# The next head's keys by token move into the buffer of the keys used up; they are turned, and their rotary sum is made, a step later

## The chip, the core and the metric

The kernel runs on one core of a Trainium2 chip. The metric is the device time of one execution in microseconds (us), the median of several runs. TensorE (PE) multiplies and transposes into eight PSUM banks, VectorE (DVE) and ScalarE (ACT) work on SBUF and PSUM, GpSimd (POOL) works on SBUF and issues the gathers, and SyncE (SP) issues the other transfers from a queue written out by hand. Semaphores order the engines; each engine takes its own instructions in program order.

## What is computed

One inference step of a two-layer decoder trunk over 1024 prompt tokens and 8 sample rows that each have 1024 cached tokens:

```python
proj = rms_norm(x, norm1_g) @ w_in              # columns [pool | q | k | v]
q, k = rope(q, pos), rope(k, pos)
pool_y = pool_mixer(u, ...)                     # running means, then a small matmul
o = attend(q, k, v, lam)                        # a = softmax(q1 k1) - lam * softmax(q2 k2);  o = a @ v
x = x + concat([pool_y, rms_norm(o)]) @ w_out
x = x + conv_ffn(rms_norm(x))                   # (silu(conv(a)) * b) @ w_down
# also returned: the rotated keys k and the values v of every new token, by token
```

There are four heads to a layer, of 128 columns each. The sample rows read their past keys and values from a paged cache through a page table.

## The kernel before, in words

Activations lie with features on partitions and T = 1032 tokens (1024 prompt tokens, 8 sample rows) along the free axis. Large products run three times, with high and low parts, on 344 tokens at a time.

**Steps.** Attention goes head by head. `it` counts heads over both layers (0 to 7), and each head has eight steps `s`, one for each block of 128 query tokens. While PE does the attention of head `it`, it fills the gaps with the input projection of head `it + 1` (`take(fill, n)` issues n matmuls, line L508): first the keys (three slices of 344 tokens), then the queries, then the values. In the last head of a layer the fill is the output projection instead. So there are six heads, three to a layer, that prepare a next head, and all that is changed here happens in those six (in a first head of a layer the keys are prepared before the steps).

**Keys.** ACT copies a key slice into `k_buf[it % 2]` (`take_k`, L1407). SP then copies the buffer with its 32-row halves swapped into `rot` by four transfers (`rotate(it, 0)`, L1012), and DVE multiplies by cosine and sine and adds (`rope_k`: L1872, L1873, L1881). The last of these raises `roped`. The queries go the same way (`rotate(it, 1)`, `rope_q_parts`: L1875, L1876; `rope_q_sum`: L1881, L1894, L1895) through the same `rot`, so SP's four transfers of the queries wait until the keys' sum has read `rot`. Next in SP's queue is the load of a weight unit or chunk (`load_k`, L958, L963 or L980), and behind it the store of the keys (`store_k`, L1018).

**Keys by token.** For the output the keys are also needed with tokens on partitions. PE turns them 128 by 128 (`turn_k(it, r, b)`: r = 0 and 1, four transposes each, line L559, into bank b), ACT copies each half into `k_tok` (`take_k_tok`, L1433), and SP stores it. `k_tok` lies in the same area as `v_T`, the values by feature; so ACT's first copy of a value slice (`take_v`) waits for that store.

**The cached tokens.** For the sample rows, POOL gathers pages of the cache (`load(it, n)`, L1231): 16 for each head, each 512 KB, into four page buffers; pages 0 to 7 are keys, 8 to 15 values. PE multiplies the value pages in two halves, `sample_values(it, 0)` in step 5 and `sample_values(it, 1)` in step 6 (L663, into bank 6). The gathers of pages 12 to 15 reuse the four buffers, so POOL issues them when the first half is through; the second half waits for them. The weights of that product come from a chain of small operations of DVE, ACT and PE in steps 4 and 5: `soft_minima` (L2034), `turn_minima` (PE, L637), `soft_least` (L2039, L2041), `spread_minima` (PE, L643, L645), `soft_shift` (L2047 to L2053), an exponential on ACT (L1496), `soft_sums` (L2058), `spread_sums` (PE, L651), `soft_weights` (L2066 to L2075). Each PE part of the chain uses bank 6, as do the turned probabilities (`turn_p`, L596), the turned output (`turn_out`, L618, copied out by ACT at L1491) and half of the turned keys; PE claims a bank by waiting until its last user has freed it.

Of the kernel before, what the change touches and what calls it, by code (L numbers as in the profile page):

```python
# [151 lines left out]
def hybrid_decoder_kernel(nc, x_prompt, x_sample, cache_k, cache_v, state_pool, state_conv, page_table, w_in, pool_w,  # L152
# [3 lines left out]
    with ExitStack() as ctx:  # L156
# [46 lines left out]
        def area(at, width):  # L203
            return arena[:, at:at + width]
# [3 lines left out]
        k_buf = (area(0, T), area(3096, T))  # L208
        rot = area(4128, T)
        v_T = area(5160, T)  # L210
        k_tok = area(5160, 1024).rearrange("p (a b) -> p a b", a=QT_N)
        v_tok = area(6200, 1024).rearrange("p (a b) -> p a b", a=QT_N)
        a_T = area(7224, 1024).rearrange("p (a b) -> p a b", a=2)
        bq = area(8248, T)
# [221 lines left out]
            return rot if it % N_HEADS else rot_first  # L436

        def k_tok_of(it):
            return k_tok if it % N_HEADS else k_tok_first

        def page_landed(eng, it, n):
            eng.wait_ge(page_in[n % 4], (it * 4 + n // 4 + 1) * 16)
# [4 lines left out]
        def _(pe):  # L447
# [242 lines left out]
            for l in range(DEPTH):  # L690
# [61 lines left out]
                for h in range(N_HEADS):  # L752
# [8 lines left out]
                    for s in range(QT_N):  # L761
# [23 lines left out]
                                turn_out(it - 1, QT_N)  # L785
                        if s == 4:
                            turn_minima(it)
                        if s == 5:
                            if not final:
                                turn_k(it + 1, 0, 6)  # L790
                                turn_k(it + 1, 1, 7)
                        if s == 7 and not final:
                            small_k(it + 1)
                        if final and s == 0:
                            weigh(it, s)
                        if s == 5:
                            sample_values(it, 0)
                        take(fill, counts[s] - 2 * part)
                        if s == 4:
                            spread_minima(it)  # L800
                        if s == 6:
# [134 lines left out]
        def _(sp):  # L936
# [34 lines left out]
            def load_chunk(l, c):  # L971
                if c == 0:
                    sp.wait_ge(y_spilled, 16 * N_HEADS * (l + 1))
                if c >= N_HEADS:
                    sp.wait_ge(o_spilled[c - N_HEADS], 16 * (l + 1))
                it = l * N_HEADS + N_HEADS - 1
                if c < RAW_CHUNKS:
                    r = raw_chunk(l, c)
                    raw_taken(r)
                    sp.dma_start(chunk_buf(l, c), spill[c]).then_inc(raw_in[r % SLOTS], 16)  # L980
                else:
                    if c == RAW_CHUNKS:
                        sp.wait_ge(roped, 2 * it + 2)
                    elif c == RAW_CHUNKS + 1:
                        full(sp, ("s", it - 1, QT_N - 1, 1))
                        freed(sp, ("kt", it - 1, 1))
                    else:
                        full(sp, ("vt", it, 1))
                        full(sp, ("vs", it))
                    sp.dma_start(chunk_buf(l, c), spill[c]).then_inc(chunk_in[c - RAW_CHUNKS], 16)  # L990
# [332 lines left out]
        def _(act):  # L1323
# [84 lines left out]

            def take_k(it, t):
                l, h = it // N_HEADS, it % N_HEADS  # L1410
                raw(it, "k", U_K(h), t, k_buf[it % 2])

            def take_q(it, t):
# [6 lines left out]

            def take_v(it, t):
                l, h = it // N_HEADS, it % N_HEADS
                if t == 0:
                    act.wait_ge(k_out_s, 16 * (it + 1))
                    if h == 0:
                        act.wait_ge(d_done, (l + 1) * N_HEADS)
                raw(it, "v", U_V(h), t, v_T)

            def take_k_tok(it):
# [97 lines left out]
            for l in range(DEPTH):  # L1527
# [54 lines left out]
                for h in range(N_HEADS):  # L1582
                    it = l * N_HEADS + h
                    final = h == N_HEADS - 1
                    for s in range(QT_N):
# [31 lines left out]
                                    chunk_high(l, c)  # L1617
                            split_hi(l, U_V(h + 1))
                        if s == 5:
                            if not final:  # L1620
                                take_k_tok(it + 1)
                            take_values(it, 0)
                        if s == 7 and not final:
                            take_small_k(it + 1)
                        if final:
# [119 lines left out]
        def _(dve):  # L1745
# [342 lines left out]
            for l in range(DEPTH):  # L2088
# [19 lines left out]
                for h in range(N_HEADS):  # L2108
                    it = l * N_HEADS + h
                    final = h == N_HEADS - 1  # L2110
                    for s in range(QT_N):
# [30 lines left out]
                        if s == 4:  # L2142
                            soft_minima(it)
                            soft_least(it)
                            if not final:
                                rope_k(it + 1)
                            soft_shift(it)
                        if final:
                            for n in slices_in(s, FILL_OUT, SLICE_OUT, 1):
                                add_out(l, n)  # L2150
# [173 lines left out]
```

## Time and profile before

| | us |
|---|---|
| median of three runs (lowest, highest) | 2679.53 (2674.64, 2681.28) |
| the profiled execution | 2683.66 |
| its span, first to last instruction | 2681.7 |
| busy in it: PE / DVE / POOL / ACT | 2510.6 / 1415.7 / 792.7 / 728.1 |

The span is what the engines' records cover; the execution's own time has 2 us around it. The six heads that prepare a next one take about 82 us each; of the rest, the feed-forward parts are most. PE is the engine that is nearly always busy, so the other engines' busy time matters only where PE waits for them.

### The profile page before, as it was taken

The page shows a single profiled execution, that of the slowest core. Times are in us where ns is not written, and L with a number is a line of the kernel's source. Part 1 is how long each engine was busy: PE and PEld are TensorE (multiplying, and loading weights), DVE is VectorE, ACT ScalarE, POOL GpSimd, SP SyncE. Part 2 cuts the span into 40 slices and gives each one's busy share as a digit, 9 for nine tenths or more (in the row PEclk, how much of TensorE's full clock was granted, in tenths as well). Part 3 has the DMA queues.
Part 4 walks back from the last instruction along what each step waited for, and adds up shares of the span by engine and source line. Part 5 has one row for each costly group of instructions (what it writes and reads, how often), then busy time and mean ns, then how long its engine had stood idle before and what let it go on. Part 6 is the DMA issues. An engine that isn't in the chain of part 4 may idle for free.

```text
span 2681.7 us, 40943 instructions
## 1 busy us (share of the span) xinstructions
PE 2510.6 (94%) x16378; PEld 2358.7 (88%) x16378; DVE 1415.7 (53%) x1917; ACT 728.1 (27%) x1385; POOL 792.7 (30%) x539
## 2 busy tenths in 40 slices
PE   7988879889999999999998889898999999999996
PEld 7877768889999999999897777788999999999996
DVE  6656455364444555554575555545544455555446
ACT  4234442331111111111143343324211111111114
POOL 2166545212212212212123566531221221221210
PEclk9989989999999999999999999899999999999997
DMA  4255553111111111111123555530211011111101
GB/s 155 91 159 172 161 182 107 48 48 48 41 42 36 47 47 47 47 47 67 40 60 127 163 156 160 168 94 10 71 42 44 34 47 47 47 47 47 47 24 64
DMA packets 79041, 210.23 MB, mean 78 GB/s; under 512 B 9354, under 2 KB 30626, under 8 KB 78672
## 3 DMA queue, kind: packets, MB, share of 16 engines
q1 hardware_dynamic: 58304, 140.50, 15.8%
q0 software_dynamic: 18496, 67.58, 8.0%
q8 instruction: 69, 1.13, 0.2%
q10 hardware_dynamic: 2144, 0.79, 0.1%
q14 instruction: 28, 0.23, 0.0%
HBM read 180.83 MB, written 20.01 MB: 75 GB/s over the span
## 4 chain that ended last, share of the span: by engine, by line
PE 82%; DVE 6%; issue 4%; ACT 4%; DMA 2%; POOL 2%; ACTq 0%; SPq 0%; DVEq 0%; POOLq 0%
PE bank L845 35%; PE bank L869 19%; PE bank L508 9%; PE bank L523 5%; PE bank L607 2%; PE bank L582 2%; DMA arena<-in_cache_v,idx 1%; PE bank L663 1%; PE bank L596 1%; PE bank L686 1%; PE bank L908 1%; DVE arena L1837 1%; POOL w_lo L1195 1%; ACT arena L1462 1%; POOL arena L1231 1%
## 5 line engine op out<-in xcount | busy, mean ns | idle before, releaser
L1311 POOL TENSOR_TENSOR w_lo<-w_raw,w_hi 128x1024 fp32r<-128x1024 f32 x126 | 310.5, 2464 | 1176.5 <-ACT w_hi L1659 1176.5
L2211 DVE TENSOR_TENSOR resid<-bank,resid 128x1032 f32<-128x1032 f32 x336 | 414.2, 1233 | 97.2 <-PE bank L869 97.2
L845 PE MATMUL bank<-act_hi,w_hi 128*128 128x344 f32 x2016 | 433.4, 323 | 3.7 <-DVE arena L2185 3.7
L845 PE MATMUL bank<-act_hi,w_lo 128*128 128x344 f32 x2016 | 427.6, 320 | 0.0
L845 PE MATMUL bank<-act_lo,w_hi 128*128 128x344 f32 x2016 | 426.7, 320 | 0.0
L845 PEld LDWEIGHTS bank<-act_hi,w_hi 128*128 128x128 f32 x2016 | 336.1, 189 | 7.6 <-issue 3.9
L845 PEld LDWEIGHTS bank<-act_hi,w_lo 128*128 128x128 f32 x2016 | 340.7, 189 | 0.0
L845 PEld LDWEIGHTS bank<-act_lo,w_hi 128*128 128x128 f32 x2016 | 338.1, 188 | 0.0
L869 PE MATMUL bank<-gate_hi,w_hi 128*128 128x344 f32 x1008 | 239.1, 346 | 14.8 <-DVE gate_lo L2205 8.6
L508 PE MATMUL bank<-act_hi,w_hi 128*128 128x344 f32 x672 | 223.8, 333 | 0.0
L508 PE MATMUL bank<-act_hi,w_lo 128*128 128x344 f32 x672 | 223.1, 332 | 0.0
L508 PE MATMUL bank<-act_lo,w_hi 128*128 128x344 f32 x672 | 219.3, 326 | 0.0
L869 PE MATMUL bank<-gate_hi,w_lo 128*128 128x344 f32 x1008 | 216.1, 323 | 0.0
L869 PE MATMUL bank<-gate_lo,w_hi 128*128 128x344 f32 x1008 | 215.7, 322 | 0.0
L869 PEld LDWEIGHTS bank<-gate_hi,w_hi 128*128 128x128 f32 x1008 | 158.7, 192 | 50.2 <-DVE resid L2211 23.6
L1671 ACT ACTIVATE arena<-arena 128x1024 f32<-128x1024 f32 x44 | 46.7, 1062 | 511.8 <-DVE arena L2193 511.8
L1195 POOL TENSOR_TENSOR w_lo<-w_raw,w_hi 128x1024 fp32r<-128x1024 f32 (+1 forms) x56 | 134.4, 2401 | 171.1 <-ACT w_hi L1350 170.9
L1977 DVE TENSOR_REDUCE stat<-bank 128x1 f32<-128x128 f32 (+7 forms) x128 | 90.9, 752 | 178.2 <-PE bank L588 178.2
L869 PEld LDWEIGHTS bank<-gate_hi,w_lo 128*128 128x128 f32 x1008 | 171.9, 191 | 0.0
L869 PEld LDWEIGHTS bank<-gate_lo,w_hi 128*128 128x128 f32 x1008 | 171.4, 190 | 0.0
L2201 DVE TENSOR_TENSOR arena<-bank,arena 128x1032 f32<-128x1032 f32 x44 | 54.4, 1235 | 197.8 <-PE bank L845 197.5
L1239 POOL TENSOR_TENSOR arena<-arena 128x1024 f32<-128x1024 f32 x64 | 152.4, 2386 | 14.8 <-DMA arena<-q_rows 13.8
(238 smaller groups left out, 3955.6 us busy)
## 6 DMA issues: line engine op xcount, KB each, us to landing
w_raw<-in_w_up SPq DMA_DIRECT2D x88, 512.0 KB, 3.6
w_raw<-in_w_down SPq DMA_DIRECT2D x44, 512.0 KB, 3.4
w_raw<-in_w_in SPq DMA_DIRECT2D x32, 512.0 KB, 3.6
out<-arena SPq DMA_DIRECT2D x22, 512.0 KB, 3.3
arena<-arena SPq DMA_DIRECT2D x64, 129.0 KB, 2.6
w_raw<-in_w_out SPq DMA_DIRECT2D x16, 448.0 KB, 4.3
mix_spill<-arena SPq DMA_DIRECT2D x12, 516.0 KB, 2.9
arena<-in_x_prompt SPq DMA_DIRECT2D x8, 512.0 KB, 10.8
```

The lines of the kernel that those rows point to most:

```text
L508: ins = pe.matmul(bank[:, b, 0:TW], w_of(w, l, n, k), x[:, k, cols(t)], start=(k == 0 and m == 0), stop=(k == KC - 1 and m == 2))
L523: ins = pe.matmul(bank[:, b, 0:TW], w_of(w, l, U_O + m, c), x[:, c, cols(t)], start=(c == 0 and a == 0), stop=(c == KC - 2 and a == 2))
L582: pe.matmul(bank[:, b + n, 0:w], q[rows, i * P:(i + 1) * P], k[rows, at:at + w], start=True, stop=True)
L607: ins = pe.matmul(bank[:, b, 0:P], a_T[:, r, n * P:(n + 1) * P], v_tok[:, j, :], start=(j == 0), stop=(j == i))
L845: ins = pe.matmul(grp(u[0])[:, t, :], w_of(w, l, n, k), x[:, k, cols(t)], start=(k == 0 and n_ == 0), stop=(k == KC - 1 and n_ == 2))
L869: ins = pe.matmul(grp(u[0])[:, t, :], w_of(w, l, n, m), x[:, cols(t)], start=(n_ == 0), stop=(n_ == 2))
L1195: pool.tensor_tensor(w_lo[:, slot, 0:width], w_raw[:, r % SLOTS, 0:width], w_hi[:, slot, 0:width].bitcast(F32), ALU.subtract).then_inc(w_l ...
L1239: pool.tensor_tensor(kp, kp, q_row, ALU.mult).then_inc(k_mul, 1)
L1311: pool.tensor_tensor(w_lo[:, slot, :], w_raw[:, r % SLOTS, 0:1024], w_hi[:, slot, :].bitcast(F32), ALU.subtract).then_inc(w_lo_done, 1)
L1977: dve.tensor_reduce(stat[:, s % 2, c:c + 1], flat(b)[:, 0:width], AX_X, ALU.min).then_inc(att_bias, 1)
L2201: dve.tensor_tensor(tiles(gate), grp(u[0]), tiles(gate), ALU.mult).then_inc(fg_free[u[0]], 1)
L2211: dve.tensor_tensor(tiles(resid[:, m, :]), grp(u[0]), tiles(resid[:, m, :]), ALU.add).then_inc(fg_free[u[0]], 1)
```

## The change

The keys by token of the next head, `it + 1`, are put into `k_buf[it % 2]`, the buffer of the keys of head `it`, whose last use is PE's scores of step 7 (issued in step 6). Turning them therefore moves from step 5 to step 6, behind those scores: the first four transposes go ahead of the last fill of the step and the other four into its middle. ACT's copies move along. ACT's first copy of a value slice no longer waits for a store of keys; its first copy of a key slice (from the layer's third head on) and SP's load of a chunk into `k_buf[0]` do. On DVE the three operations of `rope_k` move from the end of step 4, ahead of `soft_shift`, to the end of step 5.

```diff
-        k_tok = area(5160, 1024).rearrange("p (a b) -> p a b", a=QT_N)
+
+        k_tok = [k[:, 0:1024].rearrange("p (a b) -> p a b", a=QT_N) for k in k_buf]
...
-            return k_tok if it % N_HEADS else k_tok_first
+            return k_tok[(it - 1) % 2] if it % N_HEADS else k_tok_first
...
-                        if s == 5:
-                            if not final:
-                                turn_k(it + 1, 0, 6)
-                                turn_k(it + 1, 1, 7)
+                        rest = counts[s] - 2 * part
+                        if s == 6 and not final:
+                            turn_k(it + 1, 0, 7)
+                            take(fill, rest // 2)
+                            rest -= rest // 2
+                            turn_k(it + 1, 1, 6)
...
-                        take(fill, counts[s] - 2 * part)
+                        take(fill, rest)
...
                         full(sp, ("s", it - 1, QT_N - 1, 1))
-                        freed(sp, ("kt", it - 1, 1))
+                        sp.wait_ge(k_out_s, 16 * (it + 1))
...
             def take_k(it, t):
                 l, h = it // N_HEADS, it % N_HEADS
+                if t == 0 and h >= 2:
+                    act.wait_ge(k_out_s, 16 * it)
...
             def take_v(it, t):
                 l, h = it // N_HEADS, it % N_HEADS
-                if t == 0:
-                    act.wait_ge(k_out_s, 16 * (it + 1))
-                    if h == 0:
-                        act.wait_ge(d_done, (l + 1) * N_HEADS)
+                if t == 0 and h == 0:
+                    act.wait_ge(d_done, (l + 1) * N_HEADS)
...
                         if s == 5:
-                            if not final:
-                                take_k_tok(it + 1)
                             take_values(it, 0)
+                        if s == 6 and not final:
+                            take_k_tok(it + 1)
...
                             soft_least(it)
-                            if not final:
-                                rope_k(it + 1)
                             soft_shift(it)
+                        if s == 5 and not final:
+                            rope_k(it + 1)
```

DVE in step 4 of the second head of layer 0, before (the lines of the changed kernel are one to three higher; L2041 ends `soft_least`, L2047 begins `soft_shift`):

```order
L2034 TENSOR_REDUCE arena<-parts_b 128x16 [waits k_reduced]
L2039 TENSOR_REDUCE arena<-bank 16x1 [waits bank6_full]
L2041 TENSOR_SCALAR arena<-con,arena 16x16 [waits bank6_free]
L1872 TENSOR_TENSOR arena<-arena,con 128x1032 [waits rotated_landed]
L1873 TENSOR_TENSOR arena<-arena,con 128x1032
L1881 TENSOR_TENSOR arena<-arena 128x1032 [waits dve_step]
L2047 COPY arena<-bank 128x16 [waits bank6_full]
```

DVE in the changed kernel, at the end of step 5 of the same head (L2078 is the last operation of `soft_weights`, L1980 the first of step 6):

```order
L2074 TENSOR_TENSOR arena<-arena,bank 128x8x9
L2076 TENSOR_TENSOR arena<-arena,bank 128x72
L2078 TENSOR_TENSOR small<-con,arena 8x8 [waits bank6_free]
L1875 TENSOR_TENSOR arena<-arena,con 128x1032 [waits rotated_landed]
L1876 TENSOR_TENSOR arena<-arena,con 128x1032
L1884 TENSOR_TENSOR arena<-arena 128x1032 [waits dve_step]
L1980 TENSOR_REDUCE stat<-bank 128x1 [waits bank2_full]
```

The three operations have left the soft chain and stand behind its end; SP's four transfers of the queries wait for the third of them, wherever it is.

PE in step 5 of that head, before (L651 is `spread_sums`, L618 `turn_out`, L559 the turned keys, L663 `sample_values`):

```order
L651 MATMUL bank<-arena,con 128x16 [waits soft_sum_done,bank6_free]
L618 MATMUL bank<-con,arena 128x128 [waits bank7_free,bank6_free]
L559 MATMUL bank<-con,arena 128x128 [waits roped,bank6_free]
L559 MATMUL bank<-con,arena 128x128 x3
L559 MATMUL bank<-con,arena 128x128 [waits bank7_free]
L559 MATMUL bank<-con,arena 128x128 x3
```

PE in the changed kernel, from the turned output of step 6 to the second half of the value pages (L619, L560, L509 and L664 are the lines that were L618, L559, L508 and L663):

```order
L619 MATMUL bank<-con,arena 128x128 [waits bank7_free,bank6_free]
L560 MATMUL bank<-con,arena 128x128 [waits roped,bank7_free]
L560 MATMUL bank<-con,arena 128x128 x3
L509 MATMUL bank<-act_hi,w_lo 128x344
L509 MATMUL bank<-act_lo,w_hi 128x344
L509 MATMUL bank<-act_hi,w_hi 128x344 [waits w_lo_done,bank0_free]
L560 MATMUL bank<-con,arena 128x128 [waits bank6_free]
L560 MATMUL bank<-con,arena 128x128 x3
L509 MATMUL bank<-act_hi,w_lo 128x344
L509 MATMUL bank<-act_lo,w_hi 128x344
L509 MATMUL bank<-act_hi,w_hi 128x344
L664 MATMUL bank<-arena 1x128 [waits page_landed2,page_landed1,page_landed3,page_landed0,bank6_free]
```

Before, those six matmuls of fill stood there without the eight transposes. SP's queue has the same transfers in the same order in both kernels; only what two of them wait for has changed.

## Rows read from the trace of the kernel before

**Rows 1.** The page, part 1: busy time and share of TensorE and its weight loads.

```profile
PE 2510.6 (94%) x16378; PEld 2358.7 (88%) x16378; DVE 1415.7 (53%) x1917; ACT 728.1 (27%) x1385; POOL 792.7 (30%) x539
```

**Rows 2.** Waits of PE, 180 to 390 us: waiter, releaser, total, times, longest.

```profile
PE bank L663 <- DMA arena<-in_cache_v,idx: 6.7, 3, 2.4
PE bank L618 <- DVE arena L2073: 5.7, 3, 2.0
...
PE bank L596 <- DVE arena L2053: 0.6, 2, 0.3
```

**Rows 3.** Waits of PE, 1490 to 1700 us, the same three heads of layer 1.

```profile
PE bank L663 <- DMA arena<-in_cache_v,idx: 6.1, 3, 2.4
...
PE bank L596 <- DVE arena L2053: 0.3, 1, 0.3
```

**Rows 4.** Timeline of PE, second head: start, duration, line, shapes, count, idle before.

```profile
273.94 0.33 PE L618 MATMUL bank<-con,arena 128*128 128x128 f32 x1 [1.86 <-DVE arena L2073]
274.73 1.25 PE L559 MATMUL bank<-con,arena 128*128 128x128 f32 x8 [0.46 <-ACT arena L1491]
276.07 3.30 PE L663 MATMUL bank<-arena 128*1 128x128 f32 x64
...
289.70 3.31 PE L663 MATMUL bank<-arena 128*1 128x128 f32 x64 [2.38 <-DMA arena<-in_cache_v,idx]
...
294.26 1.77 PE L582 MATMUL bank<-arena 64*128 64x512 f32 x8
```

**Rows 5.** Timeline of DVE, the same head, steps 4 to 6.

```profile
263.74 1.22 DVE L1872 TENSOR_TENSOR arena<-arena,con 128x1032 f32<-128x1032 f32 x1
...
273.92 0.15 DVE L2075 TENSOR_TENSOR small<-con,arena 8x8 f32<-8x8 f32 x1
283.38 1.29 DVE L1977 TENSOR_REDUCE stat<-bank 128x1 f32<-128x512 f32 x2 [9.31 <-PE bank L588]
...
285.62 1.22 DVE L1875 SCALAR_TENSOR_TENSOR arena<-arena,con 128x1032 f32<-128x1032 f32 x1
...
289.19 1.22 DVE L1881 TENSOR_TENSOR arena<-arena 128x1032 f32<-128x1032 f32 x1
```

**Rows 6.** Timeline of SP's queue, the same head: issue, and how long issuing took.

```profile
267.39 3.69 SPq L1012 DMA_DIRECT2D arena<-arena  x4
272.13 0.34 SPq L963 DMA_DIRECT2D w_raw<-in_w_out  x1
276.69 0.40 SPq L1018 DMA_DIRECT2D out<-arena  x1
```

**Rows 7.** Timeline of POOL, the same head: first gather of pages 12 to 15.

```profile
279.70 1.00 POOL L1231 DMA_INDIRECT arena<-in_cache_v,idx  x1 [7.60 <-PE bank L663]
```

**Rows 8.** Windows of one microsecond: busy by engine, then PE clock, DMA share, GB/s.

```profile
277.00:278.00 1.00, 1.00 (x28) 0.66 (x24) 0.00 (x0) 0.00 (x0) 0.00 (x0) 0.50 0.37 114
288.00:289.00 1.00, 0.00 (x0) 0.00 (x0) 0.93 (x3) 0.00 (x0) 0.00 (x0) 1.00 0.39 160
290.00:291.00 1.00, 1.00 (x28) 0.68 (x23) 0.75 (x3) 0.00 (x0) 0.00 (x0) 0.50 0.00 0
```

**Rows 9.** DMA queues, 276 to 292 us: packets, MB, packet time as share of 16 engines.

```profile
q0 software_dynamic: 576, 2.10, 40.5%
q1 hardware_dynamic: 1040, 0.52, 10.8%
```

**Rows 10.** DMA queues, 262 to 276 us: the rotation of the queries and the next load.

```profile
q1 hardware_dynamic: 336, 0.99, 26.4%
```

**Rows 11.** DMA, 298 to 308 us: four gathers beside a broadcast and a load.

```profile
DMA packets 872, 3.01 MB, mean 301 GB/s; under 512 B 110, under 2 KB 126, under 8 KB 871
```

**Rows 12.** DMA, 244 to 254 us: gathers beside a load and the keys' rotation.

```profile
DMA  0000965999949979279789999989899999994422
...
DMA packets 616, 2.09 MB, mean 209 GB/s; under 512 B 109, under 2 KB 109, under 8 KB 615
```

**Rows 13.** Timeline of PE, first head of layer 0: the second half of its value pages.

```profile
208.83 1.93 PE L663 MATMUL bank<-arena 128*1 128x128 f32 x64 [2.31 <-DMA arena<-in_cache_v,idx]
```

## Prediction, made before the changed kernel was run

> **What bounds the kernel now.** I read the page first, then the waits of PE, then the timelines of one of the six heads that prepare a next one, engine by engine, and last the DMA. PE is busy for 94% of the span [rows 1], so an edit gains or loses what it takes from or gives to PE's path, and the question is for what PE waits near the places touched. The list of waits [rows 2, 3] names three: the second half of the value pages, where PE waits for the gathers (6.7 us in three heads, 6.1 in the three of the other layer, about 2.1 a head); the turned output of step 5, held up because bank 6 is still in the hands of `soft_weights` (5.7 in three heads); and the turned probabilities, held up by `soft_shift` (0.6 in two heads of layer 0 and 0.3 in one of layer 1, so 0.3 in three of six). I follow the second head of layer 0, since the others look alike. On PE [rows 4]: turned output at 273.94, the eight transposes of the keys at 274.73 for 1.25, the first half of the pages at 276.07 for 3.30, and the second half at 289.70 after 2.38 of waiting. PE reached that last place at 287.3.
>
> **The change part by part.**
>
> *Rope on DVE.* The three operations begin at 263.74, and SP's transfers, which wait for the third, begin at 267.39 [rows 5, 6]: 3.65 us ahead of `soft_shift`. Taking them away lets `soft_shift` run up to 2 us earlier, but PE gets no more of it than the 0.3 that it waited, in three heads: what follows on DVE and ACT waits for PE's next scores. The two big waits stay: the output's is for `soft_weights`, which comes after those scores. In the new place the operations cost PE nothing, since DVE idles for 9.31 us between 274.07 and 283.38 [rows 5]. They begin at 274.07, or 0.3 earlier in the three heads, and end 3.65 later, at 277.4 in this head. If that cover were gone, the maxima of step 7 would be late by what sticks out.
>
> *Turning on PE.* The eight transposes leave the stretch ahead of the first half of the pages. That half then needs only the copy out of the turned output, for which PE waits 0.46 as it does now, and begins at the transposes' place: 276.07 less 274.73, so 1.34 earlier. The transposes come back ahead of the second half, so PE reaches that half when it did before, 287.3 or 0.3 earlier. All now hangs on when the four gathered pages have landed. If that did not move, nothing is gained; if they land 1.34 earlier, as the gathers are released by the first half [rows 7], each head gains 1.34; if they land later, each head loses that.
>
> *ACT and the stores.* The two copies of the keys go with the transposes into the wait for the pages, the store of keys with them (it was issued at 276.69 [rows 6]; it will be at about 288). ACT's dropped wait for that store held nobody up whom PE waits for. The two new waits for stores are met long before: `take_k` asks for a store of the head before, and SP's chunk follows its own store in the queue with nothing due behind it until step 7. I cost these at nothing; their cover is the idle end of step 6, and they would cost a store's landing if it were gone.
>
> *SP's queue.* This is the part that decides. The four transfers of the queries wait for the keys' sum, so they go from 267.39 to 277.4, and the load behind them, at 272.13 now, goes to about 281.5 (277.4 plus the 3.69 that issuing four took, and a little). Both now fall on the gathers of pages 12 to 15, which begin at 279.70 now [rows 7] and at about 277 to 278 in the changed kernel. In the trace of before these two transfers had the DMA engines to themselves.
>
> *What the pages then cost.* The four gathers are 2.10 MB, and take 40.5% of 16 us, 6.5 us of all 16 engines [rows 9]; they flow until about 288.4 (39% of the microsecond from 288 [rows 8]), and PE begins 1.3 later. The rotation of the queries and the load are 0.99 MB and take 26.4% of 14 us, 3.7 us [rows 10]. Together that is 3.09 MB, flowing from about 277.9 (the store issued at 276.69 is seen from the next microsecond on [rows 8]). How fast do mixed queues run? Beside a broadcast and a load, four gathers ran at 301 GB/s in all [rows 11]; beside a load and the keys' rotation, gathers ran at 209 GB/s over ten microseconds, of which the first was idle, so 232 [rows 12]. The first rate ends the flow at 288.2, the second at 291.2. My case is between: the rotation (four times 32 rows of 1032 numbers, 0.53 MB) with a little more than as much of the gathers beside it, 1.15 MB together, goes at 232, taking 5.0 us, the other 1.94 MB at 301, taking 6.4. That gives 289.3, 0.9 later than now, a mean of 271 GB/s. In the three heads without the 0.3, it is 1.2 later.
>
> The row says first that the gathers' time to land was set with the engines to themselves; going by it alone, an earlier release means earlier pages. The Trainium skill, "DMA: Bandwidth & Descriptors", section "Issuing engines are not separate DMA queues", says that transfers started by different engines end up on the same 16 DMA engines and interleave. By the first the six heads would gain 8.0 us, by the second they lose what the moved transfers take. The trace agrees with the page as far as the slower mixed rates show it.
>
> *The clock.* In this head the granted clock falls to half (1.2 GHz) at the end of the wait for the pages: it is 0.50 from 290 to 291 [rows 8], and the pages' product takes 3.31 where it takes 1.93 in the first head, whose wait of 2.31 left the clock at its full 2.4 GHz [rows 4, 13]. So a fall costs up to 1.4. Single heads differ, and four of six are like this one. A wait longer by 1 should bring the fall to the other two: 2 x 1.4 = 2.8. Where it falls already, some of the slow time moves under the longer wait: I take 0.5 a head, -2.0.
>
> *The sum.* 3 x 0.9 + 3 x 1.2 = 6.3, plus 0.8 of clock: +7 us. Bounds: the gain of all that the pages could give, -8.0 with -5.6 of clock below; above, the flow at 232 throughout (3 x 2.8 + 3 x 3.1 = 17.7, plus 2.8).
>
> The profiled execution took 2683.66, 4.1 above the median of 2679.53, so +7 means 2690.7 in that one, and 2686 in the median. 0.3% is 8 us, about what a measurement of this kernel can tell from no change.
>
> **The rivals.**
>
> *The forecast: the later transfers use up the earlier release.* Between 0 and 1.4 later for the pages; -1 to +8 us. 0.42.
>
> *The pages land earlier: faster.* It is so if the mixed traffic runs faster than 294 GB/s (3.09 MB from 277.9 to 288.4), and the full 1.34 needs 337. For it: 301 is above the break-even. Against it: the keys' rotation never ran beside gathers at that rate. At full effect, 6 x 1.34 = 8.0, and with waits of 1 us the four falls of the clock go too, 5.6: 2666 to 2671. The page named above, in "Specifications", gives about 358 GB/s as what one core gets from HBM; by that figure, an estimate, the flow would end at 286.5 and the full gain be had. No run here shows that rate held. 0.20.
>
> *The rotation slows the gathers for its whole stretch: slower.* From a mean of about 260 GB/s downward (pages 1.4 later, 8.4 us in six heads) the loss passes 8 us; at 232 it is 18 to 20. For it: the one stretch where gathers and a rotation meet gives 232, and there too the engines were busy nearly throughout. Against it: there the gathers were paced by POOL, and the load takes its share only once. 2688 to 2699. 0.33.
>
> *The queries' rotation lands too late for DVE: slower.* DVE's `rope_q_parts` runs at 285.62 and the queries' sum ends at 290.41; PE's first scores that need it come at 294.26 [rows 4, 5]. By the flow above the rotation is through at about 283, so it would have to be 6 us later than that to cost PE anything; from there each microsecond costs six. 0.05.
>
> So faster 0.20; same 0.42; slower 0.38. The range that should hold the time 8 times in 10 is 2669 to 2698: on the low side the earlier pages with half of the clock's part, on the high side the flow at 232 without all of it. The likeliest case alone is 2678 to 2688.
>
> **What would show it.** Right: in the changed kernel DVE's keys' sum ends about 277.4 on this head's clock; the first half of the pages begins 1.34 earlier; SP's four transfers are issued as the gathers begin; the DMA share stays above nine tenths until the pages have landed; PE's wait at the second half grows from 2.1 to about 3.2 a head, with half clock behind it in all six. The wait of the turned output for `soft_weights` stays at 1.9, and that of the turned probabilities for `soft_shift` is gone. Wrong: a wait for the pages that has shrunk, with the queues' megabytes through sooner, or PE waiting at the scores of the next head for the queries.

## The result, and the profile after

The changed kernel takes 2698.09 us, the median of four runs (2695.16 to 2700.31), against 2680.41 (2674.64 to 2681.78) of the kernel before on the same chip: a ratio of 1.0063, with a 95% interval of 1.0050 to 1.0076. It is slower by about 17 us. The profiled execution took 2700.31 with a span of 2698.2. In what follows, lines of the changed kernel are one to three higher than those of before (L664 is L663, L619 is L618, L570 is the first matmul of the next head's queries, L569 before).

The page, part 1, and the spans with the mean granted clock, of the changed kernel and then of the kernel before, show nearly the same work for PE [rows 1] in a longer span:

```profile
PE 2514.0 (93%) x16378; PEld 2364.7 (88%) x16378; DVE 1416.7 (53%) x1917; ACT 728.6 (27%) x1385; POOL 792.9 (29%) x539
```

```profile
core 0: 2698.2 us, clock 0.964
```

```profile
core 0: 2681.7 us, clock 0.967
```

The waits of PE in the three heads of layer 0 and then in those of layer 1 answer to [rows 2, 3] (waiter, releaser, total, times, longest):

```profile
PE bank L664 <- DMA arena<-in_cache_v,idx: 11.1, 3, 3.8
PE bank L619 <- DVE arena L2076: 5.9, 3, 2.0
...
PE bank L664 <- DMA arena<-in_cache_v,idx: 13.2, 3, 6.3
...
PE bank L619 <- DVE arena L2076: 5.8, 3, 1.9
```

The wait for the pages went from 12.8 to 24.3 us over the six heads. The one for `soft_weights` stayed, and the one of the turned probabilities for `soft_shift` is gone. The timeline of PE in the second head answers to [rows 4]:

```profile
277.02 0.33 PE L619 MATMUL bank<-con,arena 128*128 128x128 f32 x1 [1.95 <-DVE arena L2076]
277.81 2.99 PE L664 MATMUL bank<-arena 128*1 128x128 f32 x64 [0.46 <-ACT arena L1494]
...
293.94 3.59 PE L664 MATMUL bank<-arena 128*1 128x128 f32 x64 [3.76 <-DMA arena<-in_cache_v,idx]
...
302.83 0.27 PE L570 MATMUL bank<-con,arena 128*8 128x128 f32 x1 [0.69 <-ACT arena L1483]
```

DVE, SP and POOL in the same head answer to [rows 5 to 7]:

```profile
277.00 0.15 DVE L2078 TENSOR_TENSOR small<-con,arena 8x8 f32<-8x8 f32 x1
277.08 1.21 DVE L1875 TENSOR_TENSOR arena<-arena,con 128x1032 f32<-128x1032 f32 x1
...
279.48 1.23 DVE L1884 TENSOR_TENSOR arena<-arena 128x1032 f32<-128x1032 f32 x1
...
287.93 1.23 DVE L1878 SCALAR_TENSOR_TENSOR arena<-arena,con 128x1032 f32<-128x1032 f32 x1 [0.85 <-DMA arena<-arena]
...
280.74 2.41 SPq L1015 DMA_DIRECT2D arena<-arena  x4
283.19 0.58 SPq L966 DMA_DIRECT2D w_raw<-in_w_out  x1
290.40 0.40 SPq L1021 DMA_DIRECT2D out<-arena  x1
...
281.09 1.00 POOL L1234 DMA_INDIRECT arena<-in_cache_v,idx  x1 [7.44 <-PE bank L664]
```

The keys' sum ends at 280.71, and within 0.4 us the queries' rotation and the first of the four gathers are issued; the load follows. The DMA queues from 276 to 292 us (packets, MB, share of 16 engines) answer to [rows 9], and two windows show the flow in its first six microseconds and behind them:

```profile
q0 software_dynamic: 565, 2.06, 39.6%
q1 hardware_dynamic: 460, 1.05, 23.0%
```

```profile
281.00:287.00 6.00, 6.00 (x41) 5.47 (x42) 1.57 (x3) 3.05 (x8) 4.59 (x6) 0.92 0.84 203
287.00:292.70 5.70, 2.99 (x21) 2.38 (x19) 4.77 (x8) 2.86 (x9) 0.00 (x0) 0.95 1.02 378
```

Three windows of one microsecond (busy by engine, then PE clock, DMA share, GB/s) answer to [rows 8]:

```profile
290.00:291.00 1.00, 0.18 (x2) 0.00 (x0) 0.93 (x4) 0.67 (x2) 0.00 (x0) 1.00 1.01 408
...
292.00:293.00 1.00, 0.00 (x0) 0.00 (x0) 0.93 (x3) 0.00 (x0) 0.00 (x0) 0.57 1.13 348
...
298.00:299.00 1.00, 1.00 (x7) 1.00 (x6) 0.00 (x0) 0.00 (x0) 0.00 (x0) 0.51 0.00 0
```

The clock falls to half (1.2 of 2.4 GHz) inside the wait, at about 292.1, and stays there until 299.0, five microseconds into work. In the kernel before it fell at 289.2 and was back by 292.6, three microseconds into the work that began at 289.70:

```profile
289.00:290.00 1.00, 0.30 (x8) 0.27 (x12) 1.00 (x3) 0.00 (x0) 0.00 (x0) 0.59 0.01 4
...
292.00:293.00 1.00, 1.00 (x27) 0.60 (x17) 0.00 (x0) 0.00 (x0) 0.00 (x0) 0.70 0.00 0
```

Over the six heads, read in the same way, with the time at half clock taken from one-microsecond windows from 6 us ahead of the second half to 10 us behind its start:

| head | 1 | 2 | 3 | 4 | 5 | 6 | sum |
|---|---|---|---|---|---|---|---|
| wait for the pages, before | 2.31 | 2.38 | 2.02 | 2.38 | 1.49 | 2.18 | 12.8 |
| after | 3.81 | 3.76 | 3.52 | 3.91 | 6.27 | 3.06 | 24.3 |
| turned output of step 5 to second half, after less before | 1.62 | 1.16 | 0.97 | 1.08 | 3.25 | 0.45 | 8.5 |
| second half to L569 / L570, before | 6.52 | 7.90 | 8.08 | 7.87 | 6.51 | 7.88 | 44.8 |
| after | 8.95 | 8.89 | 8.13 | 8.13 | 8.88 | 8.11 | 51.1 |
| at half clock there, before | 0 | 3.42 | 3.40 | 3.40 | 0 | 3.42 | 13.6 |
| after | 6.82 | 6.84 | 3.42 | 3.42 | 6.84 | 3.42 | 30.8 |

So 8.5 us of the 16.5 by which the spans differ are later pages, and 6.3 (51.1 less 44.8) are the same work at half clock behind them. The rest, about 2, is the net of 3.4 lost between the wait for the maxima (L637) and the turned output of step 5, and some 1.8 gained elsewhere. Behind that wait, from 4 us ahead of its end to 10 behind, half clock came for 17.1 us in the six heads before and for 27.3 after, though the wait itself was the same, 2.2 to 2.5 us.

The fifth head stands out. The timelines of POOL, DVE and PE there, and three windows of one microsecond:

```profile
1599.80 1.54 POOL L1234 DMA_INDIRECT arena<-in_cache_v,idx  x1 [6.39 <-PE bank L664]
...
1599.23 1.23 DVE L1884 TENSOR_TENSOR arena<-arena 128x1032 f32<-128x1032 f32 x1
...
1614.92 3.59 PE L664 MATMUL bank<-arena 128*1 128x128 f32 x64 [6.27 <-DMA arena<-in_cache_v,idx]
```

```profile
1601.00:1602.00 1.00, 1.00 (x10) 1.00 (x8) 0.00 (x0) 0.45 (x1) 0.69 (x2) 1.00 0.42 91
1602.00:1603.00 1.00, 1.00 (x9) 0.62 (x9) 0.00 (x0) 0.37 (x2) 0.69 (x2) 1.00 1.19 107
1603.00:1604.00 1.00, 1.00 (x14) 0.88 (x11) 0.48 (x1) 0.00 (x0) 0.83 (x1) 1.00 0.46 90
```

Here the first half of the pages ran at full clock (1.93 us), so POOL came to its first gather while DVE was still in the keys' sum; the issue took 1.54 us instead of 1.00, and three microseconds of flow ran at 90 to 107 GB/s. In the text below this is called the collision: a first gather that is issued while DVE is in the keys' sum.

### The profile page after: what moved, and what is told of

It reads as the page before. It is cut to its first block, busy times and chain, and to the rows that moved or that the text cites. A ratio compares the mean times of both kernels' runs of the same rounds, so it can differ in the third digit from the quotient of the medians.

```text
span 2698.2 us, 40941 instructions
## 1 busy us (share of the span) xinstructions
PE 2514.0 (93%) x16378; PEld 2364.7 (88%) x16378; DVE 1416.7 (53%) x1917; ACT 728.6 (27%) x1385; POOL 792.9 (29%) x539
## 4 chain that ended last, share of the span: by engine, by line
PE 83%; DVE 6%; ACT 4%; issue 3%; DMA 3%; POOL 2%; ACTq 0%; SPq 0%; DVEq 0%; POOLq 0%
PE bank L848 35%; PE bank L872 19%; PE bank L509 9%; PE bank L524 5%; PE bank L608 3%; DMA arena<-in_cache_v,idx 2%; PE bank L583 2%; PE bank L664 1%; PE bank L597 1%; PE bank L687 1%; PE bank L911 1%; DVE arena L1840 1%; ACT arena L1465 1%; POOL w_lo L1198 1%; DVE act_lo L1832 1%
## 5 line engine op out<-in xcount | busy, mean ns | idle before, releaser
L509 PE MATMUL bank<-act_hi,w_hi 128*128 128x344 f32 x672 | 225.7, 336 | 0.0
L509 PE MATMUL bank<-act_hi,w_lo 128*128 128x344 f32 x672 | 225.5, 336 | 0.0
L509 PE MATMUL bank<-act_lo,w_hi 128*128 128x344 f32 x672 | 220.7, 328 | 0.0
L1980 DVE TENSOR_REDUCE stat<-bank 128x1 f32<-128x128 f32 (+7 forms) x128 | 90.9, 752 | 175.7 <-PE bank L589 175.7
```

The costliest lines, as they stand in the source:

```text
L509: ins = pe.matmul(bank[:, b, 0:TW], w_of(w, l, n, k), x[:, k, cols(t)], start=(k == 0 and m == 0), stop=(k == KC - 1 and m == 2))
L1980: dve.tensor_reduce(stat[:, s % 2, c:c + 1], flat(b)[:, 0:width], AX_X, ALU.min).then_inc(att_bias, 1)
```

## The experiments

**Theory A** says that the loss comes from the later keys' sum: it lets SP's rotation and load go only when the gathers go, so the pages are late, and PE's longer wait brings half clock. **Theory B**, the rival, says that it comes from the later turning: eight transposes, with two claims of a bank, ahead of the second half of the pages. The expectations of experiments 2 to 4 name a Theory C as well: that only DVE's work in its new place is to blame, by holding up POOL's gathers. The later sum can't be tried without the later turning, as the transposes wait for it (`roped`). The table shows all kernels. The waits are those for the pages, in the six heads. The last two columns split the times of a kernel's runs by their mean granted clock: the median of time x (1 - clock), and that of the rest, time x clock. Being two medians, they need not add up to the median time (in experiment 6 they exceed it by 4 us). Half clock inside a wait counts in the first of them too, so they are a guide and no exact account, and a step of 0.001 in the clock is 2.7 us.

| kernel | ratio to before, 95% interval | waits for the pages, six heads | by clock | rest |
|---|---|---|---|---|
| before | 1 | 2.3 2.4 2.0 2.4 1.5 2.2 | 83.1 | 2597.9 |
| changed | 1.0063 (1.0050 to 1.0076) | 3.8 3.8 3.5 3.9 6.3 3.1 | 93.1 | 2605.0 |
| 1: keys' sum back | 0.9978 (0.9966 to 0.9991) | 0.9 0.9 0.6 1.0 0.8 1.0 | 85.6 | 2589.4 |
| 2: store behind the pages | 1.0068 (1.0055 to 1.0081) | 4.1 7.5 5.8 3.8 2.8 4.5 | 94.5 | 2605.5 |
| 3: load first | 1.0011 (1.0001 to 1.0021) | 2.2 6.1 2.2 3.3 2.1 1.7 | 83.3 | 2602.9 |
| 4: both | 1.0006 (0.9995 to 1.0016) | 1.9 1.6 1.7 3.1 2.0 4.6 | 80.6 | 2602.1 |
| 5: gathers held back | 1.0066 (1.0048 to 1.0084) | 3.5 4.3 3.1 4.3 3.1 3.3 | 98.5 | 2598.8 |
| 6: PE kept busy | 1.0038 (1.0023 to 1.0053) | 0 1.2 3.1 2.6 2.2 2.7 | 80.6 | 2612.2 |
| 7: product first, on 1 | 0.9925 (0.9906 to 0.9944) | 0 0 0 0 0 0 | 74.4 | 2584.0 |
| 8: keys' sum behind `soft_shift` | 0.9990 (0.9979 to 1.0000) | 0.7 0.9 1.0 1.1 0.8 0.6 | 88.4 | 2589.6 |
| 9: product first, on before | 0.9976 (0.9964 to 0.9987) | 0.9 1.2 0.6 1.3 0.5 1.1 | 85.6 | 2588.4 |
| 10: product first, on changed | 1.0027 (1.0017 to 1.0037) | 1.9 3.0 1.7 3.2 3.4 2.7 | 92.8 | 2596.8 |

### 1. The keys' sum back in its old place

```diff
                             soft_least(it)
+                            if not final:
+                                rope_k(it + 1)
                             soft_shift(it)
-                        if s == 5 and not final:
-                            rope_k(it + 1)
```

> The changed kernel with the three rotary operations of the keys back in step 4, ahead of the soft shift; the turning stays in step 6 and the keys by token stay in the used-up buffer. Theory A (the rotation of the queries, the load behind it and the store of keys run beside the gathers of pages 12 to 15 and make them late): the rotation and the load go back ahead of the gathers, the gathers are released about 1.3 earlier than before the change, and TensorE's wait for the pages falls to about 0.8 us a head: faster than before the change by 8 to 14 us (ratio 0.995 to 0.997). Theory B (the later turning itself holds something up: banks 6 and 7, ScalarE's copies): still slower than before the change, ratio 1.002 or more.

It measured 2674.03 us, faster than both kernels. The turning stands where the change put it, so Theory B falls: with the DVE part undone, the loss is gone and a gain of 6 us stands in its place. The waits of PE, heads of layer 0 and then of layer 1, and the second half of the second head:

```profile
PE bank L664 <- DMA arena<-in_cache_v,idx: 2.3, 3, 0.9
...
PE bank L664 <- DMA arena<-in_cache_v,idx: 2.8, 3, 1.0
...
287.24 1.93 PE L664 MATMUL bank<-arena 128*1 128x128 f32 x64 [0.86 <-DMA arena<-in_cache_v,idx]
```

In five of the six heads the wait is 1.2 to 1.5 us shorter than before, about what the transposes left ahead of the first half, 1.34 (0.7 in the fifth), and all six second halves run at full clock with 6.51 to 6.52 us to the next head's queries. The column "rest" fell by 8.5, near the 8.0 that the prediction's second rival priced. The clock's column did not fall, though the second halves lost none: behind the wait for the maxima half clock now came for 6.8 us in all six heads, 41 in sum against 17.1 before, and the stretch from there to the turned output took 9.7 us more than before. Why it came there with that wait unchanged is open.

### 2. The store of the keys behind the pages

```diff
                     load_k(h + 3)
+                    full(sp, ("sv", it, 1))
                     store_k(it + 1)
```

> The changed kernel, but SP issues the store of keys only when the second half of the value pages is multiplied. Theory A: 0.52 MB leaves the stretch in which the pages land, at about 300 GB/s 1.7 us a head, 10 us in six, ratio to before the change 1.0025. Theory C (only VectorE's work in its new place is to blame, by holding up GpSimd's gathers): no change, 1.006.

The ratio, 1.0068, is that of the changed kernel. Two of its heads had the collision (waits of 7.5 and 5.8 us), against one in the changed kernel, so the ratio alone could hide a gain. But in the three heads where the gather was issued behind the sum, the second half begins 12.0 to 13.4 us behind the end of the sum, as in the changed kernel (12.2 to 13.2 in five heads). The store issued at 290.40, while the pages still flow, costs nothing that can be measured, and its share of Theory A falls.

### 3 and 4. The load ahead of the queries' rotation, alone and with the late store

```diff
                     rotate(it + 1, 0)
-                    rotate(it + 1, 1)
                     load_k(h + 3)
+                    rotate(it + 1, 1)
```

> The changed kernel with SP's load of the next unit ahead of the rotation of the queries in its queue, so that it no longer waits for the keys' sum. Theory A: 0.46 to 0.53 MB leave the stretch, 1.5 to 1.8 us a head, ratio to before the change 1.0025. Theory C: no change, 1.006.

> Both of these edits in the changed kernel: only the rotation of the queries still runs beside the gathers. Theory A: about 3.3 us a head less than with the change, 20 us in six, so 0.999 of before the change; what is then left over the version with the rotary operations back in step 4 is the rotation's own share. Theory C: no change, 1.006.

The ratios are 1.0011 and 1.0006, some 14 us below the changed kernel, and alike, so the store again costs nothing. Theory C, which expected no change, falls as the whole cause. Theory A had expected 1.0025 and 0.999, so it put the load's share too low and the store's too high; what is left in 4 over experiment 1 is 0.28%. With the load out of the flow the second half begins 11.1 to 11.5 us behind the keys' sum in four of the six heads of each, and 12.2 to 13.2 in five heads of the changed kernel. So the load is worth about 1.5 us a head in the pages, 9 in six heads at most; the other 5 and more are clock (the columns give 2.1 us to "rest" and 9.8 to the clock), and four of experiment 3's six second halves ran in 1.93. Where the first gather was issued during the keys' sum (the second head of experiment 3), the wait was 6.1 us as in the fifth head above.

### 5. The gathers held back until the keys' sum is done

```diff
                     full(pool, ("sv", it, 0))
+                    if n == 12 and it % N_HEADS < N_HEADS - 1:
+                        pool.wait_ge(roped, 2 * (it + 1) + 1)
```

> The changed kernel, with one wait more: GpSimd issues the gather of page 12 only when VectorE's sum of the next head's keys is done, in the six heads. Theory A now reads: the second half of the pages begins at the end of the keys' sum plus what four gathers, the queries' rotation and the load take together, about 13 us; where the gathers are issued during the sum they only collide with it (the gather's issue took 1.54 us instead of 1.00 in the fifth head) and come in 1.3 us later. So holding them back costs nothing: no gather issue of 1.5 us is left, the longest wait for the pages falls from 6.3 to about 4, the six waits lie between 3 and 4.5, and the time is that of the changed kernel or up to 4 us below, 2694 to 2699. The rival, that an earlier gather always helps, expects each head's pages later by what the gather is held back, 0.2 to 1 us, and the time 1 to 6 us above the changed kernel.

Holding back cost nothing: 1.0066. No issue of 1.5 us is left, and the waits lie between 3.1 and 4.3. POOL in the fifth head, and PE's waits in layer 1:

```profile
1599.47 1.00 POOL L1236 DMA_INDIRECT arena<-in_cache_v,idx  x1 [7.83 <-DVE arena L1886]
```

```profile
PE bank L664 <- DMA arena<-in_cache_v,idx: 10.7, 3, 4.3
```

In that head the second half now begins 12.2 us behind the keys' sum, and 14.5 in the changed kernel, so the collision is worth 2.3 us there. In the time that shows as little as was expected of one such head. An earlier gather doesn't help as long as it meets the sum.

### 6. Idle PE given work that nothing needs

```diff
+                        if s == 6 and not final:
+                            idle(pe, 7)
+                            for _ in range(6):
+                                pe.matmul(bank[:, 7, 0:TW], ident, cos[:, 0:TW], start=True, stop=True)
                         if s == 6:
                             sample_values(it, 1)
```

> The changed kernel, with six more matmuls of 344 columns put ahead of the second half of the pages in the six heads; they multiply constants into bank 7, and nothing reads what they write. They are work added: some 2 to 3 us a head that the wait for the pages covers. If the lost time is only the later pages, the time stays that of the changed kernel, about 2698, or goes up by a few us where a head's wait is shorter than the added work. If a good part of it is the granted clock that falls to half in the longer wait (second halves of 2.99 to 3.59 us instead of 1.93, and 8.1 to 8.9 us from there to the next head's first fill instead of 6.5), the second halves take 1.93 again in most heads, the stretch behind them 6.5 to 7, and the time falls by 6 to 14 us, to 2684 to 2692, although work was added.

With 21.8 us of work added, the time fell to 2688.72, 9 us below the changed kernel by the medians and 7 by the ratios. The added matmuls over the whole execution, and with the second half in the second head:

```profile
L807 PE MATMUL bank<-con 128*128 128x344 f32 x72 | 21.8, 452 | 0.0
```

```profile
292.96 3.63 PE L807 MATMUL bank<-con 128*128 128x344 f32 x12
297.75 1.93 PE L664 MATMUL bank<-arena 128*1 128x128 f32 x64 [1.16 <-DMA arena<-in_cache_v,idx]
...
304.27 0.27 PE L570 MATMUL bank<-con,arena 128*8 128x128 f32 x1 [0.69 <-ACT arena L1487]
```

All six second halves take 1.93 us, and the stretch from there to L570 is 6.5 in each. That stretch is 12.0 us shorter than in the changed kernel, and the way from the turned output to the second half 5.3 longer. The ratios' intervals just overlap (1.0050 and 1.0053); the clock's column, down by 12.5 where "rest" is up by 7.2, says the same as the rows. So the half clock behind the wait is a cost of its own: it was taken away with the pages as late as they were or later (13.9 to 14.7 us behind the keys' sum in the five heads that show a wait, four of which had the collision). Half clock behind the wait for the maxima fell too, from 27.3 to 13.7 us, which gave another 6 us in the profiled executions, and that part the matmuls are not shown to have caused.

### 7, 9 and 10. Useful work in that place

PE's output product of step 6 (`weigh`, 1.28 us) needs no page. It goes ahead of the second half, on top of experiment 1 (7), in the kernel before (9) and in the changed kernel (10):

```diff
+                        if s == 6 and not final:
+                            weigh(it, s)
                         if s == 6:
                             sample_values(it, 1)
...
-                        if not (final and s == 0):
+                        if not (final and s == 0) and (final or s != 6):
                             weigh(it, s)
```

> The first experiment's kernel (keys rotated on VectorE in step 4 again, keys turned in step 6), with PE's output product of step 6 put ahead of the second half of the pages in the six heads, a product that hangs on no page. The first experiment still waited 0.6 to 1.0 us a head for the pages. If the product's inputs are ready by then, the wait goes and its 5 us come back: a ratio of about 0.996 to before, 2669 to 2672. If the product itself waits for the softmax or for its bank in the new place, the wait only changes its name and the time is that of the first experiment, 2674, or above it.

> The kernel before, with PE's output product of step 6 ahead of the second half of the pages in the six heads, as in the experiment that reached 2658, but with none of the change. If that gain came from the product's place alone, the ratio here is the same, about 0.9925 (2660 to 2664). My theory says that it needs both: the kernel before waits 2.1 us a head for the pages, and the product covers 1.28 of it, so 0.8 a head stays; 6 x 1.28 = 7.7 us, and up to 5.6 us of clock in the four heads whose second halves run at half clock: 2667 to 2675, a ratio of 0.995 to 0.998.

> The changed kernel as it is, with the same product ahead of the second half of the pages in the six heads. Its waits of 3.1 to 6.3 us are longer than the product (1.28), so each head should get back the product's 1.28 and, where the clock then stays up, 1.4 to 2.4 more at the stretch behind it: 2680 to 2691, a ratio of 0.999 to 1.004, still 20 us or more above the same edit without the later rotation. If the ratio is 0.995 or less, the later rotation costs less than I hold, and the loss was only the order on PE; if it is 1.006 as without the edit, the start of the scores is what waits for the pages' traffic, whatever stands ahead of them.

Experiment 7 took 2657.84 us, 0.75% below the kernel before, and is the fastest of all; I had expected 2669 to 2672. The second head:

```profile
285.71 1.28 PE L608 MATMUL bank<-arena 128*128 128x128 f32 x10
286.92 1.93 PE L664 MATMUL bank<-arena 128*1 128x128 f32 x64
```

The wait is gone. Of the 16 us to experiment 1, 5.2 are those waits; the clock's column has 11, and in the profiled executions the stretches from the wait for the maxima to the turned output are 11.3 us shorter. The third head shows it, behind the wait for the maxima, which was 2.16 in experiment 1 and 2.15 in 7. The same five microseconds of work, first in experiment 1, then in 7:

```profile
341.96:346.96 5.00, 5.00 (x22) 4.49 (x22) 4.12 (x7) 1.04 (x4) 0.32 (x2) 0.52 0.79 255
```

```profile
340.33:345.33 5.00, 4.74 (x35) 3.79 (x34) 4.86 (x9) 1.15 (x5) 0.32 (x2) 1.00 0.79 269
```

In the six heads half clock came there for 13.6 us in experiment 7 and for 41 in 1. What decides it isn't settled, so the larger part of this gain has no shown cause.

Experiments 9 (2673.78) and 10 (2688.91) came out as expected. The product's place alone gives 0.24%, the later turning with the keys' sum left alone gives 0.22% (experiment 1), and both give 0.75%. With the later keys' sum the same edit ends at 1.0027. In its profiled execution, the slowest of its ten (2698.52), four of the six second halves still run at half clock behind waits of 2.7 to 3.4.

### 8. The keys' sum halfway, behind `soft_shift` in step 4

```diff
                             soft_shift(it)
-                        if s == 5 and not final:
-                            rope_k(it + 1)
+                            if not final:
+                                rope_k(it + 1)
```

> The changed kernel, with the three operations of the keys' sum right behind the shift of the weights' logits in step 4, so between the place of before and that of the change. Theory A (what counts is whether rotation and load are through before the gathers start) expects waits for the pages near those of the first experiment, 0.6 to 1.5 us a head, instead of 3 to 6. In exchange the chain of the sample rows' weights, which VectorE continues in step 5, may come up to 3.6 us later and PE's wait for bank 6 at the turned output with it: 1.9 becomes 2 to 5.5. Net: 2675 to 2690, below the changed kernel in any case. The rival, that the place of the turning in step 6 is what costs, expects the changed kernel's time or more.

It took 2677.97, level with the kernel before. PE's waits in layer 0, where the same two are 5.9 and 11.1 in the changed kernel:

```profile
PE bank L619 <- DVE arena L2076: 7.1, 3, 3.3
...
PE bank L664 <- DMA arena<-in_cache_v,idx: 2.6, 3, 1.0
```

The pages' wait is that of experiment 1, since rotation and load are through before the gathers, and one head of three pays 1.4 for the later `soft_weights`. What counts is when the keys' sum ends against the gathers, and 3 us of shift inside step 4 cost little.

## Why the prediction was right in its path and wrong in its size

The likeliest case, 2686 with a range of 2678 to 2688, was missed; the measured 2698.1 lies on the very edge, 2698, of the range that should hold it 8 times in 10. That it came so near is luck in part: the edge was drawn for a slower flow of the pages, and more than a third of the loss was clock. For the second head, times of after are moved back by 3.08 (277.02 less 273.94) to compare.

- **Rope on DVE: right.** The keys' sum ends at 277.6 (predicted 277.4). The 0.3 waits are gone, and the wait for `soft_weights` is unchanged.
- **Turning on PE: right.** The first half begins at 274.73, 1.34 earlier, and PE reaches the second half at 287.1 (predicted 287.3). Experiment 1 shows that this release is worth its full 8 us where nothing uses it up ("rest" fell by 8.5).
- **ACT and the stores at nothing: right** for the store (experiments 2 and 4). None of PE's waits in these heads is for a copy of a key or value slice, which ACT's moved waits would have made late.
- **SP's queue and the flow: right but for the fifth head.** The rotation is issued at 277.7 (277.4), the load at 280.1 (281.5, since issuing the rotation took 2.41 instead of 3.69), the gathers at 278.0. The second half begins at 290.9, where 290.6 was predicted. The flow's two rates were not those of the sum, 232 GB/s and then 301, but 203 and then 378 (with the store's first bytes), so that the total came so close is partly luck. The DMA share, said to stay above nine tenths, was 0.84 in the first six microseconds. In the six heads the pages' term came to 8.5, predicted 6.3: five heads have 1.06 on average against 1.05 predicted, and the fifth has 3.25. That it met DVE's keys' sum was in none of the rivals, and 2.3 of its loss are the collision (experiment 5). The Trainium skill, "DMA: Bandwidth & Descriptors", section "Issuing engines are not separate DMA queues", has transfers of different engines interleave on the same 16 DMA engines; the trace agrees: with rotation and load out of the gathers' time (experiment 1) the waits are 0.6 to 1.0 instead of 3.1 and more.
- **The clock: this step failed.** It was set at +0.8, by "some of the slow time moves under the longer wait", -2.0, and two more falls, +2.8. Behind the second halves it came to +6.3: +2.4 instead of +1.4 in each of the two heads that had no half clock there, and +1.5 in all in the four from which 2.0 was to come off. The longer wait did not take half clock under itself: in three heads it lasted 6.8 us instead of 0 or 3.4 and ran on into the work, and in the other three it came only when PE had begun again. No run shows the term of -2.0. By the split of all runs' times, the later pages and all else ("rest") make +7.1 against 6.3 predicted, and the clock +10.0 against 0.8. Experiment 6 shows it as a cost by itself. The half clock behind the wait for the maxima (27.3 us against 17.1) had not been priced at all.
- **The rivals.** The third rival's time, 2688 to 2699, is what came, but not its mechanism at its size: the pages came 1.1 later in five heads, not 1.4 and more, and more than a third of the loss is clock (6.3 of 16.5 by the rows, over half by the columns). The second, earlier pages, is what the change would do without its DVE part. The queries' rotation never made PE wait: DVE waited for it for 0.85 us in the second head, until 287.93, and for 4.67 in the fifth, until 1611.01, but the pages came later still (293.94 and 1614.92).

## What to carry to other kernels

When a step moves on one engine, follow the transfers that it releases: here three DVE operations with 9 us of idle time to lie in cost nothing themselves, but set off a rotation and a load on top of the gathers that PE waits for. Price a longer wait of TensorE as the wait plus the work behind it at half clock (1.6 to 2.4 us a head here), and put work that waits for nothing into such a wait; here it paid even where the work was useless. Split a change into its parts before it is judged: one half of this one was worth a gain, the other, on top of it, cost nearly four times as much (0.85% against 0.22%).

## What the runs showed of the hardware that was not expected

- A gather's issue on POOL took 1.54 us instead of 1.00 where it began while DVE was in the keys' sum, an operation with two inputs on 128x1032. Nine issues were of this kind (one in the changed kernel, eight in experiments 2, 3, 4 and 6): each began 0.66 us ahead of the sum's end, took 1.53 or 1.54 and ended 0.88 behind it. A tenth, in experiment 2, began 0.13 ahead of that end, took 1.01 and ended 0.88 behind it too. Held back until the sum was done (experiment 5), it took 1.00. In the kernel before, six issues of gathers began 0.3 to 0.7 us ahead of a like operation of DVE (L1872) and took 0.94. The Trainium skill, "SBUF — State Buffer", section "SBUF: two separate sides", has VectorE and GpSimd share a pair of ports that the first to start holds for its whole instruction, and names among those that take it a VectorE operation with two inputs in SBUF, against a GpSimd operation that reads SBUF. The rows agree with it: the gather reads its page numbers (`idx`) from SBUF, and it was held up only where the sum had begun first. That the ports are the reason is not shown.
- In five microseconds behind the same wait of 2.15 to 2.16 us, in the same place of the program, the granted clock was 0.52 in one kernel and 1.00 in another (experiments 1 and 7).
- Six rounds of useless matmuls, 21.8 us in all, made the kernel 7 to 9 us faster.
